# Indexer scores with block-diagonal weights, head sums on column tiles, and attention masks as pairs of 64-row products

### What is the reference?

```python
rel = jax.nn.relu(jnp.einsum('bqhd,bsd->bqhs', qi, ik))       # 8 indexer heads of 32
score = jnp.einsum('bqhs,bqh->bqs', rel, qw)                  # one score for each query and key
score = jnp.where(admissible[None], score, -jnp.inf)
_, sel = lax.top_k(score, k_top)                              # the 256 best keys of a query
logits = jnp.einsum('bqhc,bqkc->bqhk', qa, c_sel) * ATTN_SCALE
p = jax.nn.softmax(jnp.where(valid, logits, -jnp.inf), axis=-1)
o = (p @ c_sel) @ w_uv                                        # 8 heads of 64
```

### Which lines change?

Scores: the queries of one tile are first spread by GpSimd into block-diagonal weights (`spread`). One item is then 32 queries of four heads: a product of 128 rows instead of one of 32 rows. The head sums then have weights of 128x32, and the sums of four query groups go to four column groups of TensorE, one after all four relus of a chunk. The relu tiles become six deep instead of three. The head weights are folded into this layout by four tiny products beside each `cfl` transpose. Masks: the mask of a step is added by four products of 64 rows and 256 columns instead of two of 128 rows and 512 columns. Half of them read a copy of the mask whose partition halves are exchanged; two DMAs of the SyncE queue (`turn`) write it for each tile after `fin`. The planner's numbers are changed with it.

```diff
-                    for i, bk in enumerate((b0, b1)):
-                        a = 32 * (2 * (pair % 2) + i)
-                        last = pe.matmul(banks[bk][:, 0:c1 - c0], lhsT=iqT[a:a + 32, g, 128 * j:128 * (j + 1)],
-                                         rhs=ikT[a:a + 32, c0:c1], start=True, stop=True)
+                    for g, bk in enumerate((b0, b1)):
+                        last = pe.matmul(banks[bk][:, 0:c1 - c0], lhsT=spread2[p % 2][:, g, 128 * qg:128 * qg + 128],
+                                         rhs=ikT[:, c0:c1], start=True, stop=True)
...
-                    for i in range(2):
-                        h = 2 * pair + i
-                        last = pe.matmul(banks[SUM][:, 0:c1 - c0], lhsT=diag2[p % 2][:, h, :], rhs=rbuf[n % 3][:, i, 0:c1 - c0],
-                                         start=(h == 0), stop=(h == 7))
+                    claim(key)
+                    for g in range(2):
+                        for qg in range(4):
+                            last = pe.matmul(banks[SUM][32 * qg:32 * qg + 32, 0:c1 - c0], lhsT=diag2[p % 2][:, 2 * qg + g, :],
+                                             rhs=relu_buf(4 * k + qg)[:, g, 0:c1 - c0], start=(g == 0), stop=(g == 1))
...
-                    rep = mk_ap(neg_id, 0, [[pstep(neg_id), 128], [0, 4], [1, 128]])
-                    for bk in (b0, b1):
-                        pe.matmul(banks[bk], lhsT=mb2[p % 2][:, 128 * c:128 * c + 128], rhs=rep, start=True, stop=False)
+                    if c == 0:
+                        w.wait_ge(d_turn[p % 2], 32 * (p // 2 + 1))
+                    for mask, turned in ((mb2, 0), (turned2, 1)):
+                        for half, bk in ((0, b0), (1, b1)):
+                            rows, q_ = slice(64 * half, 64 * half + 64), 64 * (half ^ turned)
+                            rep = mk_ap(neg_id[rows], 64 * half, [[pstep(neg_id), 64], [0, 4], [1, 64]])
+                            pe.matmul(v3(banks[bk], 128)[:, :, q_:q_ + 64], lhsT=mask[p % 2][rows, 128 * c:128 * c + 128],
+                                      rhs=rep, start=(turned == 0), stop=False)
...
+                    for half in range(2):
+                        sp.dma_start(out=turned2[p % 2][64 * half:64 * half + 64, 0:wide],
+                                     in_=mb2[p % 2][64 * (1 - half):64 * (1 - half) + 64, 0:wide]).then_inc(d_turn[p % 2], 16)
...
+                    for g in range(2):
+                        last = pool.tensor_tensor(out=spread2[p % 2][:, g].rearrange("p (c h q) -> p c h q", c=4, h=4),
+                                                  in0=mk_ap(iqT, TX * g + 128 * j, [[pstep(iqT), 128], [32, 4], [0, 4], [1, 32]]),
+                                                  in1=mk_ap(group_f, 0, [[pstep(group_f), 128], [0, 4], [1, 4], [0, 32]]),
+                                                  op=ALU.mult)
...
-        add(('cfl', n), ('PE',), 0.06, rk + 2, [('ck', n)], banks=many)
+        add(('cfl', n), ('PE',), 0.25, rk + 2, [('ck', n)], banks=many)
...
-            add(('lg', g), ('PE',), 0.66, ra, needs, banks=[(0, 1), (2, 3)])
+            add(('lg', g), ('PE',), 0.72, ra, needs, banks=[(0, 1), (2, 3)])
```

More of the change, by code:

```diff
@@ L108, in score_items @@
 def score_items(p):
-    return [(ch, c0, c1, pair) for ch, (c0, c1) in enumerate(chunks_of(ORDER[p])) for pair in range(4)]
+    return [(ch, c0, c1, qg) for ch, (c0, c1) in enumerate(chunks_of(ORDER[p])) for qg in range(4)]
 class Planner:
@@ L227, in front_plan @@
         add(('ck', n), ('DVE',), 0.7, rk + 2, [('cr', n)] + ([('cfl', n - 2)] if n >= 2 else []), frees=[('cmm', n)])
-        add(('cfl', n), ('PE',), 0.06, rk + 2, [('ck', n)], banks=many)
-        add(('cn', n), BOTH, {'ACT': 0.2, 'DVE': 0.16}, rk + 2, [('cfl', n)], frees=[('cfl', n)])
+        add(('cfl', n), ('PE',), 0.25, rk + 2, [('ck', n)], banks=many)
+        add(('cn', n), BOTH, {'ACT': 0.4, 'DVE': 0.3}, rk + 2, [('cfl', n)], frees=[('cfl', n)])
         add(('vmm', n), ('PE',), 1.73, rk + 4, [('ut', n)] + ([('vmm', n - 1)] if n else []), banks=many, at=arrive['slab'])
@@ L286, in front_plan @@
             rs_ = EARLY[p]
-        add(('dg', p), ('POOL',), 1.9, rs_ - 5, [('ck', j + 1)] + ([('sd', SC_LAST[p - 2])] if p >= 2 else []))
-        for ch, c0, c1, pair in score_items(p):
+        add(('spread', p), ('POOL',), 1.9, rs_ - 5, [('iqe', 0, j // 4), ('iqe', 1, j // 4)] +
+            ([('sm', SC_LAST[p - 2])] if p >= 2 else []))
+        add(('dg', p), ('POOL',), 0.6, rs_ - 5, [('cn', j + 1)] + ([('sd', SC_LAST[p - 2] // 4)] if p >= 2 else []))
+        for ch, c0, c1, qg in score_items(p):
@@ L289, in front_plan @@
             w = c1 - c0
             n = item
-            needs = [('iqe', pair // 2, j // 4)] + [('ike', b) for b in range(5) if b <= (c1 - 16 + 511) // 512]
+            needs = [('spread', p)] + [('ike', b) for b in range(5) if b <= (c1 - 16 + 511) // 512]
             if n:
                 needs.append(('sm', n - 1))
-            if again is not None and ch == 0 and pair == 0:
+            if again is not None and ch == 0 and qg == 0:
                 needs.append(('fin', again))
-            add(('sm', n), ('PE',), 0.1 + w * 0.00042, rs_, needs, banks=[(0, 1), (2, 3)])
@@ L297, in front_plan @@
-            needs = [('sm', n)] + ([('sr', n - 1)] if n else []) + ([('sd', n - 3)] if n >= 3 else [])
+            add(('sm', n), ('PE',), 0.04 + 2 * w * 0.00045, rs_, needs, banks=[(0, 1), (2, 3)])
+            needs = [('sm', n)] + ([('sr', n - 1)] if n else []) + ([('sd', (n - 6) // 4)] if n >= 6 else [])
+            if n == EARLY_ITEMS:
+                needs += [('xn', 16), ('flip', 16), ('sq', 16)]
             add(('sr', n), ('ACT',), 0.14 + 2 * w * 0.000833, rs_, needs, frees=[('sm', n)])
-            needs = [('sr', n), ('dg', p)] + ([('sd', n - 1)] if n else [])
@@ L300, in front_plan @@
[L300 to L303, removed]
+            if qg == 3:
+                k = n // 4
+                needs = [('sr', n), ('dg', p)] + ([('sd', k - 1)] if k else [])
+                add(('sd', k), ('PE',), 0.3 + 2 * w * 0.00045, rs_ - 1, needs, banks=[(7,)])
+                needs = [('sd', k)] + ([('fin', again)] if again is not None else []) + ([('pad', PADDED[p])] if p in PADDED else [])
+                add(('sc', p, ch), ('ACT',), 0.1 + w * 0.000833, rs_ - 1, needs, frees=[('sd', k)])
@@ L323, in front_plan @@
             needs.append(('lg', LG_LAST[p - 2]))
+        if p == 0:
+            needs.append(('sd', EARLY_ITEMS // 4 - 1))
         add(('ab', p), ('DVE',), 0.33, ra - 40, [('qe', m, j // 4) for m in range(4)] + [('vx', 16), ('kt', 3, 4)] +
@@ L328, in front_plan @@
         add(('fin', p), ('DVE',), 0.2 + (S + PAD) * 0.00052, rc, needs + [('bm', p)])
+        add(('turn', p), ('SP',), 0.1, ra, [('fin', p)] + ([('lg', LG_LAST[p - 2])] if p >= 2 else []), lag=3.5)
         for c in range(j + 2):
-            needs = [('fin', p), ('kte', 3, 4), ('kte', 2, 4), ('kte', 1, 4), ('kte', 0, 4)] if c == 0 else [('lg', g - 1)]
+            needs = [('turn', p), ('kte', 3, 4), ('kte', 2, 4), ('kte', 1, 4), ('kte', 0, 4)] if c == 0 else [('lg', g - 1)]
             if c == 0 and g:
                 needs.append(('lg', g - 1))
-            add(('lg', g), ('PE',), 0.66, ra, needs, banks=[(0, 1), (2, 3)])
+            add(('lg', g), ('PE',), 0.72, ra, needs, banks=[(0, 1), (2, 3)])
             needs = [('lg', g)] + ([('ex', g - 1)] if g else [('cr', 16), ('xn', 16), ('vmm', 16)]) + ([('vl', 'a', g - 3)] if g >= 3 else [])
@@ L344, in front_plan @@
         add(('cv', i), ('POOL',), 0.72, -1000, [('cv', i - 8)] if i >= 8 else [('xn', 16)], at=CV_FROM + CV_EVERY * i, lag=4.0)
-    add(('gw',), ('POOL',), 4.0, -500, [('sd', SC_LAST[NT - 1])])
+    add(('gw',), ('POOL',), 4.0, -500, [('sd', SC_LAST[NT - 1] // 4)])
     add(('bw',), ('POOL',), 2.0, -500, [('fin', 12)])
@@ L358 @@
 SC_LAST = {p: max(n for n, it in enumerate(ITEMS) if it[0] == p) for p in range(NT)}
+EARLY_ITEMS = sum(len(score_items(p)) for p in range(len(EARLY)))
 STEPS = [(p, c) for p in range(NT) for c in range(ORDER[p] + 2)]
@@ L465, in build @@
         ikT = carve('R1', BF16, [P, T])
-        diag2 = [carve('R1', BF16, [P, 8, 128]) for _ in range(2)]
+        spread2 = [carve('R1', BF16, [P, 2, 512]) for _ in range(2)]
+        diag2 = [carve('R1', BF16, [P, 8, 32]) for _ in range(2)]
+        mb_off = (cursor['R1'] + 63) // 64 * 64
         mb2 = [carve('R1', BF16, [P, W0]) for _ in range(2)]
-        iw_all = carve('R1', F32, [P, NT, 8])
         rbuf = [carve('R1', BF16, [P, 2, 512]) for _ in range(3)]
+        rbuf_early = rbuf + [carve_at('R1', mb_off + 2048 * i, BF16, [P, 2, 512]) for i in range(3)]
+        rbuf += [carve_at('R0', off_idle + 8704 + 2048 * i, BF16, [P, 2, 512]) for i in range(3)]
+        quad_f = stats[:, 128:160]
+        group_f = stats[:, 160:164]
+        quad_bf = stats.bitcast(BF16)[:, 328:360]
+        iwx = [stats.bitcast(BF16)[:, 384 + 32 * i:416 + 32 * i] for i in range(2)]
```

(73 more changed lines are left out.)

36 lines of the change are left out of this document (17 added, 19 removed).

### What did one profiled run look like?

How to read it: one execution, slowest core, us unless ns; L and a number is a source line. 1 busy time by engine, 2 the same in 40 slices (tenths; PEclk the granted TensorE clock), 3 DMA queues, 4 the chain that set the end, 5 groups by cost and what they waited for, 6 DMA issues and landing times.

```text
span 1245.0 us, 23041 instructions; the slowest of 8 cores (1214.6 to 1245.0 us)
## 1 busy us (share of the span) xinstructions
PE 937.6 (75%) x7615; PEld 483.9 (39%) x7615; DVE 720.9 (58%) x1187; ACT 632.8 (51%) x951; POOL 432.2 (35%) x792
## 2 busy tenths in 40 slices
PE   2899979879888888884899999896266887867000
PEld 2456423332243233342344444353255565655000
DVE  2589796897789777665233333466512332323694
ACT  2796657977787777763422222464033433333342
POOL 2235734554344445676100000121133343432122
PEclk9999996996699788776899999998578999989555
DMA  9626999999999998799933300571269999996994
GB/s 190 165 69 77 105 110 109 109 109 107 109 109 108 109 110 112 90 110 109 163 61 35 34 1 1 169 243 52 62 195 314 296 317 320 324 291 241 273 340 197
DMA packets 67724, 188.09 MB, mean 151 GB/s; under 512 B 11383, under 2 KB 23927, under 8 KB 61456
## 3 DMA queue, kind: packets, MB, share of 16 engines
q0 software_dynamic: 44720, 87.38, 50.8%
q1 hardware_dynamic: 18272, 86.57, 22.5%
q10 hardware_dynamic: 4608, 12.58, 2.6%
HBM read 223.51 MB, written 88.08 MB: 250 GB/s over the span
## 4 chain that ended last, share of the span: by engine, by line
PE 52%; DMA 13%; ACT 11%; issue 10%; DVE 7%; POOL 3%; another core or an unknown queue 1%; ACTq 0%; SPq 0%; POOLq 0%; DVEq 0%
PE ps L1214 7%; DMA R<-u_rows,R 6%; ACT R L928 5%; DMA R<-y_rows 5%; PE pd L1334 5%; PE ps L1334 4%; PE pd L1808 4%; PE pd L1202 4%; PE pd L1241 4%; PE ps L1825 3%; PE pd L1263 3%; PE pd L1686 3%; PE pd L1246 3%; PE pd L1323 2%; PE pd L1328 2%
## 5 line engine op out<-in xcount | busy, mean ns | idle before, releaser
L1037 DVE TENSOR_SCALAR_CACHE_REDUCE R<-R 128x2064 bf16<-128x2064 f32 (+12 forms) x225 | 312.9, 1426 | 68.3 <-POOL R L774 66.1
L928 ACT ACTIVATE R<-pd 128x1024 bf16<-128x1024 f32 x152 | 154.8, 1024 | 60.6 <-PE pd L1246 54.4
L909 ACT ACTIVATE R<-pd 128x800 bf16<-128x800 f32 (+14 forms) x176 | 141.9, 841 | 40.3 <-PE pd L1202 40.0
L1214 PE MATMUL ps<-R 128*128 128x400 bf16 (+14 forms) x352 | 114.9, 429 | 15.8 <-ACT R L909 12.4
L1922 DVE COPY R<-ps 128x512 f32<-128x512 f32 x64 | 44.2, 690 | 130.6 <-PE ps L1825 97.2
L767 POOL TENSOR_SCALAR R<-R 128x1 f32<-128x1 f32 x225 | 70.0, 311 | 139.4 <-DVE R L1037 136.8
L1241 PE MATMUL pd<-R 128*128 128x512 bf16 x304 | 99.3, 411 | 13.2 <-DVE R L1052 12.7
L1808 PE MATMUL pd<-R 128*128 128x192 bf16 x1024 | 100.4, 253 | 9.8 <-issue 9.0
L774 POOL TENSOR_SCALAR R<-R 128x1 f32<-128x1 f32 x240 | 93.0, 387 | 38.9 <-POOL R L767 34.2
L1353 DVE TENSOR_TENSOR R<-R,pd 128x512 f32<-128x512 f32 x64 | 43.9, 687 | 104.1 <-ACT R L1343 71.6
L1808 PEld LDWEIGHTS pd<-R 128*128 128x128 bf16 x1024 | 87.6, 101 | 32.3 <-issue 24.8
(11 more groups left out here) (250 smaller groups left out, 1605.2 us busy)
## 6 DMA issues: line engine op xcount, KB each, us to landing
R<-expert_bf SPq DMA_DIRECT2D x32, 1024.0 KB
R<-x SPq DMA_DIRECT2D x32, 512.0 KB, 5.3
expert_bf<-w_eg POOLq DMA_DIRECT2D x32, 512.0 KB, 21.9
expert_bf<-w_eu POOLq DMA_DIRECT2D x32, 512.0 KB, 21.8
expert_bf<-w_ed POOLq DMA_DIRECT2D x32, 512.0 KB, 22.5
R<-expert_bf SPq DMA_DIRECT2D x32, 512.0 KB
R<-y_rows SPq DMA_DIRECT2D x16, 1024.0 KB, 30.0
out<-R ACTq DMA_DIRECT2D x16, 512.0 KB, 11.8
```

Of the source, the lines that this page charges most:

```text
L909: act.activation(out=rbuf[n % 3][:, :, 0:c1 - c0], in_=src[:, :, 0:c1 - c0], func=AF.Relu).then_inc(relu.sem, 1)
L928: act.activation(out=pT[g % 3], in_=v3(doubles[BANKS_OF[('lg', g)][0] // 2][:, 0:1024], 128), func=AF.Exp, scale=ATTN_SCALE).then_inc(expe ...
L1037: dve.tensor_scalar(out=junk2[JUNK[p]][:, 0:S], in0=score3[BUF[p]][:, PAD:PAD + S], scalar1=mids[:, n - 1:n], scalar2=None, op0=ALU.is_ge, ...
L1214: last = pe.matmul(banks[SUM][:, 0:c1 - c0], lhsT=diag2[p % 2][:, h, :], rhs=rbuf[n % 3][:, i, 0:c1 - c0], start=(h == 0), stop=(h == 7))
```

### How long did it take before?

| | |
|---|---|
| median of 3 runs | 1243.2 us (1240.26 to 1245.75) |
| the profiled execution | 1246.51 us, span of its slowest core 1245.0 us |
| spans of its 8 cores | 1214.6 to 1245.0 us |
| TensorE busy, slowest core | 937.6 us (75%) |
| VectorE / ScalarE / GpSimd busy | 720.9 / 632.8 / 432.2 us |
| chain that ended last | TensorE 52%, DMA 13%, ScalarE 11%, issue 10%, VectorE 7% |
| front with attention | ends at about 607 us; the first gate product is at about 611 us |

### What was expected?

TensorE was taken as the fullest engine between about 250 and 600 us. Gains of 26 us in attention steps and 10 in score chunks, less 8 back, gave about minus 28: 1215 us, range 1192 to 1240.

### What happened to the run time?

Run time went up by 1.7%.

The changed kernel takes 1269.78 us (median of 4 runs, 1257.14 to 1281.97) against 1241.73 us for the kernel before (4 runs). The ratio is 1.0174, with a 95% interval of 1.0112 to 1.0237; it leaves out one disturbed execution of the changed kernel (1281.97 us). The change made the kernel slower.

What follows compares the result with a forecast made beforehand.

Steps and rivals of the forecast that it cites:

- TensorE's terms: TensorE work in masks, head sums, scores and head weights: together about 77 us should go, not all on the path.
- 47 us off the masks: Mask products on TensorE: half the columns, two row halves at once, 99.3 us down to about 52.
- 80 off the head sums: Head sums on TensorE: four column groups side by side, 114.9 us down to about 35.
- 47 on the scores: Score products on TensorE: full 128-row products instead of overlapping pairs, 67.5 us up to about 115.
- small extras: Small products for the head weights on TensorE, adding about 3 us.
- the path: ScalarE gives 0.17 us a step, 26 us over 152 attention steps, and some 10 us over 44 score chunks.
- two steady attention steps: Two attention steps take 2.50 us, with ScalarE busy on exponentials for 2.15 of them.
- 3.7 and 4.1 us a chunk: Score chunks: four relus and a copy, about 3.7 us of ScalarE, against 4.1 us of TensorE.
- 8 us back: Allowance of 8 us lost for VectorE's untouched searches and mask copies passing wholly busy DMA engines.
- strongest way to the other side: Mask copy lands after 8 to 10 us, late for short tiles; head sums stay at 115 us; time about 1256 us.

### Why was the prediction wrong?

The prediction was 1215 us, with 1192 to 1240 as its range and 0.80 on faster. Measured were 1269.78 us, and a ratio of 1.0174. Below, "the last tile" is the time at which the normalisation of the last block of 128 queries begins, as the mean of the 8 cores, and "the first mask" the time at which the first block's mask is finished.

The main cause of the slowdown is the exchanged copy of each mask, two DMAs between the finished mask and the first mask product. With the same products in the same order but without the exchange the ratio fell from 1.0174 to 1.0046; and the kernel before with only the new masks took 1.0146. The copy lands 10.7 us (median, long tiles) after its issue, since the DMA engines are full of the conversions of the experts' weights, 96 DMAs that GpSimd issues beside the attention; with these moved behind it the same transfers took 3.3 us. It costs little where a tile has many steps of 128 keys (3.0 us of waits from 200 to 500 us) and most in the later tiles, where one landing of 10.74 us stands whole in the chain.

Point by point:

- TensorE's terms were right in sign and together too small. The prediction took 47 us off the masks, 80 off the head sums, and put 47 on the scores, 77 us in sum with small extras. The profile shows minus 30.2, minus 88.8 and plus 29.3, which is minus 89.7; TensorE's busy time in all fell by 48.5 us. The terms of masks and scores missed most, by 17 and 18 us, and in opposite directions, so that the sum came near by luck: the row pairs left 69.1 us for the masks and not 52, and the scores took 96.8 us and not 115. The Trainium skill, "TensorEngine Tiling (Array Packing)", under key properties, says that different tiles can load weights and multiply in parallel. The head sums agree: in column groups 352 products took 26.1 us, as full products 114.9.

- The first step that failed was the path: that ScalarE could give 26 us over the attention steps and 10 us over the score chunks once TensorE was relieved. Without the exchange, and with TensorE as much relieved, the last tile ended at 606.0 us against 603.5 us before, and the ratio was 1.0046: 5.7 us more where the step had 36 less. These 42 us are most of the 50 us between the forecast (28 less) and the ratio of the whole change (1.0174, 21.6 more). At the last tile the relief shows only where the conversions are moved behind the attention: then it was worth 31.1 us (588.4 against 557.3 us). That this is near the 36 us is in part luck, for it came elsewhere: ScalarE's idle time ahead of the relus of the scores fell by 27.9 us (35.7 to 7.8), where the step had 10, and that ahead of the exponentials by 19.0 (50.9 to 31.9), where it had 26; with the conversions in place the exponentials' fell by 2.4 us only (61.1 to 58.7). The prediction read two steady attention steps and called TensorE the fullest engine; its own rows had VectorE at 93% against TensorE's 88% from 250 to 300 us. From its 3.7 and 4.1 us a chunk the 44 chunks would give 18 us, and it took 10 without a reason. And it did not price what ran in GpSimd's queue beside them. With 10 halvings of the search instead of 16, the relief was worth 5.9 us, less than the spread of the cores, so the search's length is not the whole of it.

- The second was the term "8 us back" for VectorE's searches and the mask copies together. The copies alone cost about 16 us of kernel time (1.0174 less 1.0046 of 1241.7 us). The prediction had named full DMA engines and, as its strongest way to the other side, a landing of 8 to 10 us that is late for the short tiles. That mechanism was the right one, and its landing near the 10.7 us measured; its price of 1256 us was too low, and the part about column groups that do not overlap was wrong.

- The work added ahead of the first scores was priced at 3 us of TensorE, for the small products of the head weights, and at nothing on the path. With the new scores alone the first mask was finished at 192.2 us instead of 185.7, with the new masks alone at 185.9. These 6.5 us belong to the scores' part; which of its steps makes them was not tried.

- What stays open: whether the conversions hide the relief through GpSimd's time for their issue, through their traffic, or through the order planned around them. In favour of the first: in the changed kernel without the exchange the issues take 56 us of GpSimd between 140 and 600 us, and that 19.8 of the 54.5 us for which VectorE stands idle ahead of its counts fall together with one. Moving the conversions takes all three away at once.

### What carries over to other kernels?

A transfer put between a producer and its consumer costs its landing under the traffic that is there, so read that landing from a queue of the same stretch, not from an idle one, and look first at the shortest units of work, which cannot cover it. When the fullest engine is relieved, the time moves only if the others are waiting for that engine; an engine that is busy about half of the time, as GpSimd is here (190 of 360 us), can still matter when its queue does two jobs, the steps of a tight loop and the issue of background DMAs. Telling a scheduler the true latency need not help: with 11.5 us instead of 3.5 as the planned landing the ratio was 1.0143.

### What did the hardware show that was not expected?

- Two transfers of 64 to 272 KB each between partitions land in about the same time while the DMA engines are full: 10.9 us at 64 KB (the first tile), 11.6 us at 96 KB, 10.9 us at 272 KB, and 9.7 to 12.1 us over all 13 tiles. The last three tiles' transfers, of 80, 48 and 32 KB, took 2.8, 1.9 and 1.8 us, when the conversions were at their end (DMA share 0.22 and 0.07 from 600 to 620 us). The time follows the traffic and not the bytes. The Trainium skill, "DMA: Bandwidth & Descriptors", in its section on queues, rings and completion order, says that a DMA engine takes turns between the queues that have work, a whole packet at a time. The landings agree with that (10.7 us beside the conversions, 3.3 us without); that it is this taking of turns was not shown by itself.

- Two row pairs a step, each of two products of 64 rows and 256 columns on the two row halves, cost 70% of the two full products of 512 columns that they replaced (69.1 of 99.3 us). Side by side they stream half as many columns one after the other, which let the prediction expect half.

- In the changed kernel without exchange TensorE was about equally busy, 212 and 219 us of 310, with the conversions in place and moved, yet the granted clock was 0.89 and 0.94 on core 3. In the kernel before with the conversions moved, TensorE busy for 275 us of 310, it was 0.83. No run isolates this.
